# A front projection with raw weight tiles loaded singly, pairs reordered, and a third result slot

### Which function is being tuned?

```python
def reference(x, ln0_g, ln0_b, w_in, w_out, b_out, ln_g, ln_b, rel_bias):
    h = layer_norm(x, ln0_g, ln0_b)
    for l in range(DEPTH):
        proj = jnp.einsum('btd,dc->btc', h, w_in[l])
        qa, ka, va, qb, kb, vb, gate = jnp.split(proj, split_at, axis=-1)
        ya = dilated_mixture(heads_a(qa), heads_a(ka), heads_a(va), rel_bias).reshape(b, t, WIDTH_A)
        yb = stick_breaking(heads_b(qb), heads_b(kb), heads_b(vb)).reshape(b, t, WIDTH_B)
        y = jnp.concatenate([ya, yb], axis=-1) * jax.nn.silu(gate)
        out = jnp.einsum('btc,cd->btd', y, w_out[l]) + b_out[l]
        h = layer_norm(DEEPNORM_ALPHA * h + out, ln_g[l], ln_b[l])
    return h
```

### What was edited?

The two raw tiles of a pair get a semaphore each and are loaded one by one at different products, and the blocks A11 and A12 of the next pair are split at products 2 and 3 in place of 5. The sums of the next pair move from products 3 and 4 to products 4 and 5, behind the work on results. The pairs are taken in the order of `FIRST_TILE`, so that the value pairs no longer follow one another. A third result slot is made of the free half of one token tile and a new tile, and used for some of the results. The four stores of token chunks to `h_d` are each cut in two, and they, the three bias products (now at pair 3) and the token loads for the second pass stand at other places. The core of the diff:

```diff
@@ -142,7 +142,7 @@
-    ST_SLOTS, T_SLOTS, V_SLOTS = 2, 2, 2
+    ST_SLOTS, T_SLOTS, V_SLOTS = 3, 2, 2
...
@@ -155,17 +155,19 @@
+    FIRST_TILE = (4, 12, 8, 6, 14, 10, 16, 18)
+
         for i in range(PAIRS):
-            a, b = LEAD + 2 * i, LEAD + 2 * i + 1
+            a, b = FIRST_TILE[i], FIRST_TILE[i] + 1
             RESULTS += [(a, 2 * p), (a, 2 * p + 1), (b, 2 * p), (b, 2 * p + 1)]
...
@@ -175,6 +177,19 @@
+    SLOT, EARLIER, STORED = [], [], []
+    latest = [None] * ST_SLOTS
+    for n, kind in enumerate(KIND):
+        pair = (n % PER_PASS - 2 * LEAD) // 4
+        usable = 2 if kind == "vb" or pair >= PAIRS - 2 else 3
+        slot = min(range(usable), key=lambda k: -1 if latest[k] is None else latest[k])
+        SLOT.append(slot)
+        EARLIER.append(latest[slot])
+        STORED.append(16 * STORES[kind] + (0 if latest[slot] is None else STORED[latest[slot]]))
+        latest[slot] = n
+    ALL_STORED = [STORED[n] for n in latest]
+    HALF_STORED = max(STORED[n] for n in range(PER_PASS) if SLOT[n] == 2)
...
@@ -252,11 +263,12 @@
+        st_low = m.sb("st_low", [P, CH])
-        toe_ps = (tp[0], tp[1], vtp[0])
+        toe_ps = (tp[0], tp[1], tp[0])
-        lead_loaded, raw_loaded, s_done = m.sems("lead_loaded", LEAD), m.sem("raw_loaded"), m.sem("s_done")
+        lead_loaded, raw_loaded, s_done = m.sems("lead_loaded", LEAD), m.sems("raw_loaded", 2), m.sem("s_done")
...
@@ -282,7 +294,9 @@
-        H_PIECES = 8
+        H_PIECES, H_STEP = 16, HALF // 2
+        H_TURN = {(0, 3): (1, 0), (0, 5): (1, H_STEP), (2, 3): (1, HALF), (3, 3): (1, HALF + H_STEP),
+                  (4, 1): (0, 0), (5, 3): (0, H_STEP), (6, 1): (0, HALF), (6, 4): (0, HALF + H_STEP)}
...
@@ -320,13 +334,21 @@
+        def st_hi(n):
+
+            return st[SLOT[n]][:, 0:CH] if SLOT[n] < 2 else x_even[3][:, CH:D]
+
+        def st_lo(n):
+
+            return st[SLOT[n]][:, CH:2 * CH] if SLOT[n] < 2 else st_low[:]
+
+            done = st_stored[SLOT[n]]
+            hi, lo = st_hi(n), st_lo(n)
...
@@ -374,14 +395,13 @@
-            def load_raw(i):
-                for t in range(2):
-                    sp.dma_start(raw[t], w_tiles[LEAD + 2 * i + t]).then_inc(raw_loaded, 16)
+            def load_raw(i, t):
+                sp.dma_start(raw[t], w_tiles[FIRST_TILE[i] + t]).then_inc(raw_loaded[t], 16)
-                    sp.dma_start(h_d[chunk, part, :, k:k + HALF, :], tiles[chunk][:, k:k + HALF, :].bitcast(F32)) \
+                    sp.dma_start(h_d[chunk, part, :, k:k + H_STEP, :], tiles[chunk][:, k:k + H_STEP, :].bitcast(F32)) \
...
@@ -398,37 +418,48 @@
-                load_raw(0)
+                load_raw(0, 0)
+                load_raw(0, 1)
                 for t in range(LEAD):
                     store(sp, early(p, 0, t))
                 for i in range(PAIRS):
                     for r in range(PRODUCTS):
                         if i == 0 and r in (1, 2, 4, 6):
                             store(sp, early(p, 1, (1, 2, 4, 6).index(r)))
+                        if i < 2 and r == 1:
+                            sp.wait_ge(s_done, 4 * (PAIRS * p + i + 1))
+                            sp.wait_ge(w_split, block_split(p, i, A12))
+                            load_raw(i + 1, 0)
                         if r == (4 if i == 0 else 2) and i + 1 < PAIRS:
-                            sp.wait_ge(s_done, 4 * (PAIRS * p + i + 1))
                             sp.wait_ge(w_split, block_split(p, i, A22))
-                            load_raw(i + 1)
+                            load_raw(i + 1, 1)
+                        if r == 6 and 0 < i and i + 2 < PAIRS:
+                            sp.wait_ge(s_done, 4 * (PAIRS * p + i + 2))
+                            sp.wait_ge(w_split, block_split(p, i + 1, A12))
+                            load_raw(i + 2, 0)
                         for done, c in TURN.get((i, r - 1) if r else (i - 1, PRODUCTS - 1), ()):
                             store(sp, result(p, done, c))
                         if p == 0:
-                            if i == 0 and r == 5:
-                                store_h(1, 0)
-                            if i in (2, 3, 4) and r == 1:
-                                store_h(*((1, HALF), (0, 0), (0, HALF))[i - 2])
-                            if i == 1 and r == 3:
-                                sp.wait_ge(h_stored, 16 * 2)
+                            if (i, r) in H_TURN:
+                                store_h(*H_TURN[i, r])
+                            if i == 3 and r == 1:
+                                sp.wait_ge(h_stored, 16 * 4)
                                 for c in range(3):
                                     sp.dma_start(toe_row(c), onehot[:, c * TOE:(c + 1) * TOE]).then_inc(toe_loaded, 16)
                             if i == PAIRS - 2 and r == 3:
                                 sp.wait_ge(toe_sent, 16 * 3)
                                 for t in range(LEAD):
                                     load_lead(t)
+                            if i == PAIRS - 1 and r == 0:
+                                sp.wait_ge(s_done, 4 * PAIRS)
+                                sp.wait_ge(w_split, block_split(0, PAIRS - 1, A12))
+                                load_x(2 * QB)
                             if i == PAIRS - 1 and r == 2:
                                 sp.wait_ge(w_split, block_split(0, PAIRS - 1, S3))
-                                for n in range(QB):
+                                sp.wait_ge(st_stored[2], HALF_STORED)
+                                for n in range(1, QB):
                                     load_x(2 * QB + n)
-                        elif i == VALUE_PAIRS[2] and r == 5:
+                        elif i == PAIRS - 2 and r == 5:
                             sp.wait_ge(vend_done, VB_TILES)
                             sp.dma_start(vend_d.rearrange("(j p) b -> p j b", p=P), vend[:]).then_inc(vend_stored, 16)
                         if p + 1 == PASSES and i == PAIRS - 1 and r == 3:
...
@@ -559,8 +590,6 @@
-                if v == 0:
-                    pe.wait_ge(toe_out, 3)
...
@@ -586,11 +615,13 @@
                             transpose_values(result(p, i, C11))
                         if i - 1 in VALUE_PAIRS and r in (1, 2, 3):
                             transpose_values(result(p, i - 1, (C12, C21, C22)[r - 1]))
-                        if p == 0 and i == 1 and r == 5:
+                        if p == 0 and i == 3 and r == 5:
                             pe.wait_ge(toe_loaded, 16 * 3)
                             pe.wait_ge(rb_loaded, 16)
-                            pe.wait_ge(second_done, early(0, 1, 2) + 1)
+                            pe.wait_ge(full_done, STEPS)
                             for c in range(3):
+                                if c == 2:
+                                    pe.wait_ge(toe_out, 1)
                                 pe.matmul(toe_ps[c][0:HEADS, 0:TOE], rb[:], toe_row(c), start=True, stop=True) \
                                     .then_inc(toe_mm, 1)
...
@@ -609,7 +640,7 @@
-                    act.wait_ge(raw_loaded, 32 * (PAIRS * p + i + 1))
+                    act.wait_ge(raw_loaded[r == A22], 16 * (PAIRS * p + i + 1))
...
@@ -649,22 +680,22 @@
-                if n >= ST_SLOTS:
-                    act.wait_ge(st_stored[n % ST_SLOTS], stored_by(n - ST_SLOTS))
+                if EARLIER[n] is not None:
+                    act.wait_ge(st_stored[SLOT[n]], STORED[EARLIER[n]])
-                        act.activation(st[n % ST_SLOTS][:, 0:CH // 2], vtp[v % V_SLOTS][:, 0:CH // 2], ACT.Copy) \
+                        act.activation(st_hi(n)[:, 0:CH // 2], vtp[v % V_SLOTS][:, 0:CH // 2], ACT.Copy) \
...
@@ -737,20 +768,23 @@
-                        if i + 1 < PAIRS and r == (6 if i == 0 else 5):
+                        if i + 1 < PAIRS and r == (5 if i == 0 else 2):
                             high_block(p, i + 1, A11)
+                        if i + 1 < PAIRS and r == (6 if i == 0 else 3):
                             high_block(p, i + 1, A12)
                         if p + 1 < PASSES and i == PAIRS - 1:
                             if r in (2, 3, 5, 6):
                                 high_lead(p + 1, (2, 3, 5, 6).index(r))
                             if r in (4, 5):
-                                norm_first(QB * 2 * (p + 1) + 2 * (r - 4))
-                                norm_first(QB * 2 * (p + 1) + 2 * (r - 4) + 1)
+                                norm_first(QB * 2 * (p + 1) + r - 4)
+                            if r == 6:
+                                norm_first(QB * 2 * (p + 1) + 2)
+                                norm_first(QB * 2 * (p + 1) + 3)
                         for done, c in TURN.get((i, r), ()):
                             first(result(p, done, c))
-                        if p == 0 and i == 1 and r == 6:
-                            act.wait_ge(toe_mm, 3)
+                        if p == 0 and i == 3 and r == 6:
                             for c in range(3):
```

(66 more changed lines are left out.)

### Where does the old version spend its time?

How to read it: one execution, slowest core, us unless ns; L and a number is a source line. 1 busy time by engine, 2 the same in 40 slices (tenths; PEclk the granted TensorE clock), 3 DMA queues, 4 the chain that set the end, 5 groups by cost and what they waited for, 6 DMA issues and landing times.

```text
span 1619.1 us, 26946 instructions
## 1 busy us (share of the span) xinstructions
PE 1562.8 (97%) x8910; PEld 1341.8 (83%) x8910; DVE 1292.8 (80%) x2508; ACT 785.8 (49%) x1896; POOL 550.2 (34%) x340
## 2 busy tenths in 40 slices
PE   5998998999999999999999999999999999999997
PEld 4877876777887888888888888887999999988886
DVE  5776657878667888888888888887687887888888
ACT  4732335633225555555555555555676767641000
POOL 2000002000023333433333424243577878761332
PEclk9999999999999999999999999999999999999999
DMA  4366663354567554735474447421767778465542
GB/s 156 104 217 236 226 213 127 96 178 141 177 197 208 151 141 124 243 106 149 118 231 146 128 126 193 124 79 53 202 173 194 191 199 203 128 206 197 162 150 78
DMA packets 175215, 262.01 MB, mean 162 GB/s; under 512 B 51001, under 2 KB 107700, under 8 KB 169780
## 3 DMA queue, kind: packets, MB, share of 16 engines
q1 hardware_dynamic: 172916, 260.46, 53.7%
q10 hardware_dynamic: 2080, 0.01, 0.1%
q0 software_dynamic: 96, 0.04, 0.0%
HBM read 164.69 MB, written 91.43 MB: 158 GB/s over the span
## 4 chain that ended last, share of the span: by engine, by line
PE 65%; DVE 4%; DMA 3%; SPq 2%; issue 2%; POOL 1%; ACT 1%; DVEq 0%; POOLq 0%; ACTq 0%
PE proj_a L1501 16%; PE out_ps L2333 7%; PE wt_ps L1470 7%; PE oa_ps L1895 5%; PE z_ps L1460 4%; PE o_ps L1486 4%; PE z_ps L1459 4%; PE o_ps L1484 4%; PE pt_ps L1876 3%; PE s_ps L1867 2%; PE proj L550 2%; PE proj L547 2%; PE proj L549 2%; PE s_ps L1868 2%; SPq L1785 2%
## 5 line engine op out<-in xcount | busy, mean ns | idle before, releaser
L1524 ACT ACTIVATE z_ps<-z_ps 128x512 f32<-128x512 f32 (+2 forms) x320 | 165.9, 518 | 279.1 <-PE z_ps L1460 278.9
L1581 DVE TENSOR_TENSOR_SCAN W<-z_ps,W,zeros 128x512 f32<-128x512 f32 x192 | 245.8, 1280 | 55.4 <-ACT z_ps L1524 55.1
L1402 POOL CAST wa_hi<-wa_raw 128x1024 fp32r<-128x1024 f32 x48 | 49.9, 1039 | 499.7 <-PE proj_a L1501 296.5
L1929 ACT ACTIVATE prob<-neg_s,rows 128x256 f32<-128x256 f32 (+1 forms) x384 | 173.6, 453 | 88.2 <-DVE rows L1977 87.5
L1589 DVE TENSOR_TENSOR WT_lo<-wt_ps,WT_hi 128x512 fp32r<-128x512 f32 (+1 forms) x320 | 187.7, 587 | 6.3 <-ACT WT_hi L1532 6.2
L547 PE MATMUL proj<-h_hi,w_hi 128*128 128x512 f32 x448 | 180.2, 402 | 9.8 <-DVE w_lo L792 6.5
L550 PE MATMUL proj<-h_hi,w_lo 128*128 128x512 f32 x448 | 175.9, 393 | 0.0
L549 PE MATMUL proj<-h_lo,w_hi 128*128 128x512 f32 x448 | 175.7, 392 | 0.0
L1532 ACT ACTIVATE WT_hi<-wt_ps 128x512 fp32r<-128x512 f32 (+1 forms) x320 | 169.9, 531 | 11.1 <-PE wt_ps L1470 9.6
L1977 DVE CUSTOM_DVE_ANT_0 neg_s<-s_ps,h_lo 128x256 f32<-128x256 f32 (+1 forms) x384 | 122.7, 363 | 63.1 <-PE s_ps L1868 53.8
L1470 PE MATMUL wt_ps<-ident,W 128*128 128x128 f32 x1088 | 172.2, 273 | 0.1
(11 more groups left out here) (218 smaller groups left out, 3627.3 us busy)
## 6 DMA issues: line engine op xcount, KB each, us to landing
wa_raw<-in_w_tiles SPq DMA_DIRECT2D x48, 512.0 KB, 4.9
x_sb<-in_w_tiles SPq DMA_DIRECT2D x32, 512.0 KB, 4.3
va_d<-st SPq DMA_DIRECT2D x48, 256.0 KB, 3.2
va<-va_d SPq DMA_DIRECT2D x12, 1024.0 KB, 8.8
qk_hi_d<-st SPq DMA_DIRECT2D x32, 256.0 KB, 2.6
qk_lo_d<-st SPq DMA_DIRECT2D x32, 256.0 KB, 3.2
dv_d<-st SPq DMA_DIRECT2D x16, 512.0 KB, 3.0
qb_hi<-qk_hi_d SPq DMA_DIRECT2D x64, 128.0 KB, 3.4
```

The costliest lines, as they stand in the source:

```text
L1581: dve.tensor_tensor_scan(W[n % W_SLOTS][:, 0:width][:, ::-1], z_ps[n % Z_SLOTS][:, 0:width][:, ::-1], above[:, ::-1], first, ALU.mult, ALU ...
L1929: last = act.activation(prob[b % SCORE_SLOTS][:, col:col + nk * P], neg_s[b % NEG_SLOTS][:, col:col + nk * P], ACT.Exp, scale=-1.0, bias=r ...
```

### What were the times without the change?

| what | value |
|---|---|
| median of 3 executions | 1620.81 us (1620.44 to 1628.59) |
| profiled execution, its own time | 1621.0 us |
| its span in the profile | 1619.1 us |
| mean granted clock of TensorE | 0.992 of full speed |
| TensorE (PE) busy | 1562.8 us, 97% of the span |
| VectorE (DVE) busy | 1292.8 us, 80% |
| ScalarE (ACT) busy | 785.8 us, 49% |
| GpSimd (POOL) busy | 550.2 us, 34% |
| matmuls of the products (proj), first and last start | 71.2 and 475.1 us |

### What did the forecast say?

The prediction took TensorE to bound the front projection, stopping only for late operands. Its terms, 7 + 3 + 3 - 1.5 = 11.5 us off 1620.8, gave 1609 us, range 1600 to 1619.

### Did it help?

The edit saved 0.92% of the run time.

The changed kernel takes 1609.5 us (median of 7 executions, 1606.51 to 1615.62) against 1620.81 us before (median of 7, 1620.44 to 1628.59). The ratio is 0.9908, with a 95% interval of 0.9885 to 0.9931: about 0.9% faster.

The account below looks back on a forecast made before the run.

Parts of the forecast that it names:

- The value stops: Front projection, TensorE before value transposes: waits of 7.0 us, the longest 5.2 us, expected to go entirely.
- The clock: Front, around the 5.2 us value stop: granted clock 0.92 over 42 us, some 3.4 us lost, 3 us to return.
- Weight blocks: Front projection: splitting two blocks of each next pair sooner takes half of 6.5 us of TensorE waits, 3 us.
- New waits for raw tiles and stores: Front: raw tiles asked for sooner by ScalarE and VectorE, and changed stores, cost 1 to 2 us.
- Between the passes: TensorE's 5.4 us wait for normalised tokens: one row loads earlier, two rows' moments come later, so no gain.
- all there was to win: Front projection: four groups of TensorE stops, 19.9, 7.0, 6.5 and 3.3 us, were taken as the whole possible gain.
- The strongest way to be slower: Front: raw loads land late behind result stores, 1 us in most of 14 pairs; near 1623 us; slower by over 0.5%: 0.10.

### Why was the prediction right, and where its sum was not?

The forecast of 1609 us was met by 1609.5 us, but its 11.5 us were added up from terms that missed in both directions and offset one another, so the closeness is in good part luck. The main cause of the gain is how the transfers are placed. The steps are read from the end of the products in one trace of each kernel (475.1 us before, 468.4 after):

- With the pairs and the weight sums at their old places, the raw loads of a pair together and the stores of token chunks whole, the products ended at 476.4 us. Cutting and moving these stores brought that to 470.4, 6.0 us earlier (1616.14 and 1614.59 us in time, whose intervals overlap).
- Loading each raw tile alone and earlier, with the earlier split of two blocks that goes with it, brought it to 462.0, 8.4 us earlier (1605.15 against 1614.59 us in time). Of this, 3.5 us are stops before value transposes. About as much is clock: an estimate from the granted clock in stretches of 4 us gives 6.9 us lost in the front with the loads together and 3.4 with them apart. Half of that difference arose behind a stop that was nearly the same in both (3.1 and 3.0 us), and need not come from the loads.
- The two reorderings, of the pairs and of VectorE's weight sums, then gave 6.4 us back (462.0 to 468.4). With the old pair order alone the products ended at 462.3 us, with the sums alone put back at 464.9. In time (1605.24 and 1607.91 us against 1609.5) neither difference is clear of noise.
- Behind the front, loading the third query group earlier took 4.4 us off the next phase (its projection, proj_a, runs for 635.7 us against 640.1).

**The value stops, put at 7.0 us gained.** These are TensorE's stops before it transposes values. The size held: 7.0 us before, none after. The prediction had them go because a late raw weight load held up the weight sums on VectorE, with the value differences queued behind them, and named three means: sums behind the differences, the earlier first raw tile, and the separated pairs. The late load was the right link, but two of the three means were not needed: with the sums put back ahead, with the pairs in old order, and with both, no value stop returned. With the raw loads together again 3.5 us returned, and with the chunk stores whole as well 7.8; there VectorE stood 7.84 us before its first weight sum for a raw load. For these stops the order of the two pieces of work on VectorE does not matter once the load that the first one needs has landed. The prediction did not name the chunk stores as a cause.

The Trainium skill, "DMA: Bandwidth & Descriptors", section "Issuing engines are not separate DMA queues", says that transfers run on the same 16 DMA engines and interleave, whoever started them. No run here compares issuers; SyncE issued these loads and stores alike. Among transfers of that one issuer a load did land later behind stores: the second of two raw loads took 9.7 us behind 2 MB of stores and 5.0 us without them.

**The clock, put at 3 us gained in the front.** The prediction read 0.92 of full speed over 42 us around the first long value stop and expected most of that back. This step failed. That stretch does run at 1.00 now, but the fall behind the value stop, 0.79 over 16 us, was replaced by an equal one, 0.79 over 16 us, behind a new stop at the bias products. Taking one stop away gave the clock back only where no other stop took its place: with both reorderings put back, the stop at the bias products is absent and the clock loses 3.4 us in the front against 6.8 in the changed kernel (estimates from stretches of 4 us).

**Weight blocks, put at 3 us gained.** The prediction gave half of TensorE's 6.5 us of waits for weight blocks to the earlier split of two blocks. The gain was 1.6 (4.9 us after), and the earlier split is not shown to be its cause: with the split and the raw loads at their old places and the chunk stores whole the wait was 4.9 us as well. What took off the 1.6 is open. The waits for combines gave 1.3 that were not counted (3.3 to 2.0).

**New waits for raw tiles and stores, put at 1 to 2 us.** Such waits did not come: nobody waits for a raw tile. What came was not named: the third bias product waits 3.6 us for a bank that it now shares with the first, and ScalarE empties that bank only behind a result for which it stood 6.33 us, waiting on VectorE's combines. Sharing alone does not make the stop: in every kernel with the old order of pairs it is absent, although the bank is shared there too. In the new order, with the sums put back ahead, it is 2.1 us; in the changed kernel two of the weight sums (151.67 to 153.00 us) stand right before those combines.

**Between the passes, no gain.** Right as to the gain; the wait of the transposes for normalised tokens grew there from 5.4 us to 6.4.

**Behind the front, nothing in the sum.** The prediction called the stops before the transposes, for weight blocks and for combines all there was to win. This was its largest omission. The trace of before had a stop of 2.58 us at 499.5 us with the clock at 0.79 over 8 us around it, and the diff moved the load of the third query group, which the stopped score waits for. Stop and clock (some 1.7 us) together are about the 4.4 us: putting that load back alone made the kernel take 1616.32 us, with a stop of 2.2 us and proj_a at 639.8.

**The strongest way to be slower,** single raw loads that arrive late behind result stores, did not happen: no engine waits for them. The prediction called the third result slot off the path. No kernel took it away alone, so what it is worth is open; with it and the later bias products kept, and the pairs, the sums, the raw loads and the chunk stores put back, the products ended 1.3 us later than in the kernel before. That kernel's time was still below it (ratio 0.9957, 0.9933 to 0.9982); its trace shows the stretch behind the front 4.4 us shorter, and the rest is not clear of noise. The bias products and the token loads of the second pass were not moved by themselves either.

### What carries over to other kernels?

When an engine that works in order waits for a transfer, look first at what was issued just ahead of that transfer and how far ahead it can go, before reordering the engine's work. Count every stop of the bottleneck engine that a diff touches, also those that a profile puts down to "issue", and read in the code which transfer they wait for. When a stop goes, look for the next one that can take over its fall of the clock; here one at a shared bank did.

### What did the runs show of the hardware beyond this?

Around the entry to the dilated phase, which the edits do not touch, the granted clock fell for very different times although the waits there were alike, none over 0.5 us. The kernel with the raw loads together and the pairs and sums at their old places, by stretch:

```profile
1120.00:1140.00 20.00, 19.42 (x93) 19.25 (x94) 9.19 (x46) 11.63 (x50) 2.80 (x2) 0.54 0.82 200
1140.00:1160.00 20.00, 20.00 (x113) 20.00 (x111) 9.26 (x38) 7.93 (x29) 18.16 (x5) 0.60 0.50 171
```

and the changed kernel:

```profile
1120.00:1140.00 20.00, 20.00 (x126) 19.57 (x127) 11.98 (x53) 12.77 (x54) 1.80 (x1) 0.91 0.92 226
1140.00:1160.00 20.00, 20.00 (x181) 20.00 (x179) 15.09 (x63) 13.50 (x51) 19.32 (x5) 1.00 0.54 168
```

At 0.54 and 0.60 of full speed the first loses 17 us in these 40 (0.46 and 0.40 of 20 us each), the second 1.8. These losses are estimates from the rows. They fit the times: that kernel's profiled execution (1622.08 us, mean granted clock 0.984) is the longest of its ten, whose median is 1614.59 and whose other nine have clocks of 0.992 to 0.994. So the steps above are read from the front of the traces and not from their whole span. What decides between the short and the long fall was not tested.
